# The samples' mean moved behind eight products of the next half unit, and a low part ahead of a weight sum at one seam

## Chip, cores and metric

One core of a Trainium2 chip runs the whole program. The metric is device microseconds of one execution; the figure of a kernel is the median of several. TensorE (PE in the profile, its weight loads PEld), VectorE (DVE), ScalarE (ACT), GpSimd (POOL) and the DMA queue of SyncE (SP) each work through a list of instructions in order and wait for one another by semaphores.

## What is computed

One step of a one-layer hybrid decoder on 512 prompt tokens and 8 sequences of 8 sample tokens, with 2048 channels. `x` has 576 columns of tokens in all.

```
h = RMSNorm(x);  proj = h @ w_in            # gates, conv inputs, q, k, v, forget code
branch A: z = B * conv3(C*x_in) * silu(g_a);        a = z @ w_branch_a
branch B: S_t = diag(alpha_t) S_{t-1} + k_t^T v_t;  o_t = q_t S_t
          o = o * rsqrt(mean(o*o over the head's 512 values) + eps) * gla_norm_g
          z = o * silu(g_b);                        b = z @ w_branch_b
x = x + (sigmoid(h W_ga)*a + sigmoid(h W_gb)*b) @ w_out;   y = RMSNorm(x)
```

The mean over the head's 512 values is what the first part of the change moves.

## The kernel before, in words

Every large product is made in three passes of fp32r matmuls: high part by high part, high by low, low by high. A float32 tile is copied to its high part by ScalarE (`split_hi`, `round_hi`), and VectorE subtracts that from the tile to get the low part (`split_lo`, `subtract_lo`). The program has two stages that matter here.

**Half units.** The four heads of branch B (i = 0 to 3) are made in 80 half units, h = 0 to 79. A half unit is 128 output channels by 288 token columns: 48 matmuls of TensorE (L1621), first the 32 that use the high part of the weights, then the 16 that use the low part (`order_of`). The result stands in one of two PSUM halves, `half_bank[h % 2]`, which ScalarE reads at the head of its next turn (`save_half(h)`; counted by `half_saved`). The recurrence of a head runs beside this in small steps that tables place by the number of the half unit, 16 per head. For the step of each half unit TensorE first makes the 48 products and then the small matmuls that are due. The order is written out by hand, one loop per engine.

Four steps touch the change. `turn_v` transposes values (L1696). `level(i, l)` makes the scores of one of the levels (L1714 and L1723, at the end of the half unit); it waits for `lvl_ready`, which VectorE's `level_mult` gives, and that waits for ScalarE's `level_exp`. `mean(h, i, c)` multiplies the sums of squares `ssq` by a matrix of 1/512 (L1805), so that every partition has the mean; it writes to columns 288 and up of `half_bank[h % 2]` and waits for `ssq_ready` and for `half_saved`. After it ScalarE takes the root (`root`, L1227), and VectorE refines the inverse root and scales the outputs (`normalise`, L2009 to L2342), which counts `o_ready`.

The samples' part of the heads' outputs is c = NT = 4. Its mean stands at the end of half units 28, 44, 60 and, for the last head, 75. On TensorE half unit h begins with a wait for the `o_ready` of the mean that belongs to h - 2, since it writes to the same PSUM half. In ScalarE's turn h the order is `save_half(h - 1)`, `root`, `save_v`, `level_exp`. In VectorE's turn h, when the mean at h - 1 is a samples' one, it is `level_diff`, `level_merge`, `level_mult`, `normalise`.

**Pairs.** Behind the half units stand 76 pairs u, each of 7 products p of 24 matmuls (L1981; g = 7u + p counts them). The pieces of the weights or sums of two pieces (`add_pieces`, counted by `w_sum`) are split into a ring of three places: `split_hi(g)` on ScalarE, `split_lo(g)` on VectorE. VectorE's turn g ends what pair and product before left (`stage`), then makes the sum for product g + 3 and the low part for g + 2. In the turns named by `sum_last` the low part is first. From u = 68 (`PAIR_C`) the pairs multiply by `w_out`: the output's seam. In the first pair behind a seam the 24 matmuls of a product go by passes: eight high by high, eight with the low part of the weights (these wait for `part_lo`), eight with the low part of the other operand (these wait for `x_lo`). At this seam the other operands' high and low parts are still being made: `rest_hi` on ScalarE (L1451) and `rest_lo` on VectorE (L2788).

Of the kernel before, what the change touches and what calls it, by code (L numbers as in the profile page):

```python
# [46 lines left out]
NPROD = len(PRODUCTS)  # L47
# [48 lines left out]
def hybrid_kernel(nc, x_prompt, x_sample, state_conv, state_gla, norm_g, w_in, conv_w, w_alpha2,  # L96
# [11 lines left out]
    NT = TP // P  # L108
# [39 lines left out]
    with ctx:  # L148
# [261 lines left out]
        def head_at(h, stage):  # L410


            i, rest = (h - stage) // NHALF, (h - stage) % NHALF
            return i if rest == 0 and 0 <= i < H else None
# [10 lines left out]
        def mean_at(h):  # L425


            if head_at(h, AT_MEAN[NT] - 1) == H - 1:
                return H - 1, NT
            i, c = bit_at(h, AT_MEAN)  # L430
            return (None, 0) if (i, c) == (H - 1, NT) else (i, c)
# [1140 lines left out]
        def _(pe):  # L1572
# [38 lines left out]
            def order_of(h):  # L1611

                order = [(k, n) for k in range(KT) for n in range(len(PASSES))]
                return sorted(order, key=lambda kn: PASSES[kn[1]][0])
# [193 lines left out]
            for h in range(NH):  # L1808
                u, j = U_BODY + h // 2, h % 2
                if h >= 2:  # L1810
                    pe.wait_ge(half_saved, h - 1)
                elif h == 1:
                    pe.wait_ge(h_lo, NXT)
                i, c = mean_at(h - 2)
                if i is not None:
                    pe.wait_ge(o_ready, i * NCH + c + 1)
                if h and j == 0:
                    pe.wait_ge(hi_ready, u + 1)
                i = head_at(h - 1, AT_CHUNK[NT])
                for k, n in order_of(h)[BEFORE if h == 0 else 0:]:  # L1820
                    if i is not None and (k, n) == (1, 0):
                        sample_outputs(i)
                    if h == 0 and (k, n) == (CODE_AT, 0):
                        pe.wait_ge(h_lo, NXT)
                        forget_code(NT - 1).then_inc(code_done, 1)
                    if j == 0 and (k, PASSES[n][0]) == (0, 1):
                        pe.wait_ge(lo_ready, u + 1 + START)
                    mm = product(h, k, n)
                mm.then_inc(half_done, 1)
                i = head_at(h, AT_LOGITS)  # L1830
                if i is not None:
                    logits_of(i)
                if h == AT_MASKS:
                    pe.wait_ge(neg_part, 1)
                    pe.wait_ge(abs_done, 1)
                    for l in range(len(LEVELS)):
                        tr = nc.tensor.transpose(acc[0][:, l * P:(l + 1) * P], mask_stage[:, l * P:(l + 1) * P],
                                                 ident[:, :])
                    tr.then_inc(cst_t, 1)
                i, c = bit_at(h, AT_CHUNK[:NT])  # L1840
                if i is not None:
                    chunk(i, c)
                seq, j = bit_at(h, AT_SEQ)
                if seq is not None and j % 2 == 0:
                    pair_queries(seq, j // 2)
                i, c = bit_at(h, AT_MEAN[:NT])
                if i is not None:
                    mean(h, i, c)
                if seq is not None:
                    sample(seq, j)  # L1850
                i, n = bit_at(h, AT_KD)
                if i is not None:
                    turn_kd(i, n)
                i, m = bit_at(h, AT_V)
                if i is not None:
                    turn_v(i, m)
                i, c = mean_at(h)
                if i is not None and c == NT:
                    mean(h, i, c)
                i, l = bit_at(h, AT_LEVEL)  # L1860
                if i is not None:
                    level(i, l)
# [129 lines left out]
        def _(dve):  # L1992
# [857 lines left out]
            for u in range(NPAIR):  # L2850
                kind = kind_of(u)
                last = kind_of(u - 1) if u else "branch"
                for p in range(NPROD):
                    g = u * NPROD + p
                    v, q = (u, product_at(g - 1)) if p else (u - 1, NPROD - 1)
                    ahead = g == NPROD * (PAIR_B + 1) + 6
                    if ahead:
                        split_lo(g + 2)
                        add_pieces(g + 3)
                    if g and q >= 3:  # L2860
                        stage = (branch_a, branch_b, out_pair)[phase_of(v) - 1] if v >= PAIR_A else first[FIRST[v][0]]
                        stage(v, q)
                    sum_last = g in (NPROD * PAIR_A + 5, NPROD * PAIR_B + 5, NPROD * PAIR_C + 5)
                    behind = g == NPROD * PAIR_C - 1
                    if g and g + 3 < NG and product_at(g + 3) in (1, 2, 4, 5) and not (sum_last or behind or ahead):
                        add_pieces(g + 3)
                    if g + 2 < NG and not ahead:
                        split_lo(g + 2)
                    if sum_last:
                        add_pieces(g + 3)  # L2870
                    if behind:
                        last_made(0)
                        add_pieces(g + 3)
                    if PAIR_B <= v < PAIR_C - 1 and q >= 5:
                        made_b(v, q)
                    if g == 0:
                        dve.wait_ge(x_hi, 4)
                        x_low(3)
                    if kind == "b" and p == 0:
                        if u == 2:  # L2880
                            dve.wait_ge(c_in, 32)
                        conv_tails(u)
                        dve.wait_ge(tail_ready, FIRST[u][1] + 1)
                        if u > 4:
                            dve.wait_ge(z_out, 48 * closed_before(u))
                        conv_y(u, 0, False)
                    if kind == "b" and p in (1, 2):
                        conv_y(u, p - 1, p == 1)
                    if kind == "b" and p == 3:
                        conv_y(u, 1, True).then_inc(conv_done, 1)  # L2890
                    if kind in ("g", "o") and p >= 5:
                        close_mult(u, p - 2)
                    if last in ("g", "o") and p < 2:
                        close_mult(u - 1, p + 5)
                    if last in ("g", "o") and p == 1:
                        close_sums(u - 1)
                    for h, start in ((1, PAIR_A), (2, PAIR_B)):
                        q = SPLITS[h - 1].get(g - (start - 1) * NPROD)
                        if q is not None:
                            slot = SLOTS[h][0 if q in AHEAD[h - 1] else q]  # L2900
                            dve.wait_ge(x_hi, split_count(h - 1, q))
                            V.tensor_tensor(slot_of(slot, 1), slot_of(slot, 1, True), slot_of(slot, 0).bitcast(F32),
                                            ALU.subtract).then_inc(x_lo, 1)
                    m = u - PAIR_B
                    if 0 < m <= MADE and p == 0:
                        first_slice_lo(m - 1)
                    if 0 < m < PAIRS_B and p == 1:
                        slice_lo(u - 1, 4)
                    if 0 < m < PAIRS_B and p == 2:
                        slice_lo(u - 1, 2)  # L2910
                    for n, c in enumerate(C_LO):
                        if g - (PAIR_C - 1) * NPROD == c[0]:
                            rest_lo(n)
                    if behind:
                        last_made(1)
                    m = u - 1 - PAIR_C
                    if m >= 0 and p in (1, 3):
                        add_rows(m, p // 2)
                    if m >= 0 and p == 6 and u < NPAIR - 1:
                        weight(m, range(NT + 1), m + 1)  # L2920
                    if u == NPAIR - 1 and p == 5:
                        weight(m, LATE, m + 1)
                        dve.wait_ge(x_row_in[place(L)], 64 * (L // PLACES + 1))
                        add_last(EARLY, 0, 2, acc[1][:, 0:4 * P], 2 * L + 1)
                        weight(m, EARLY, m + 1)
                        means(EARLY, PAIRS_O, L + 1)
# [92 lines left out]
```

## Time and profile before

| | |
|---|---|
| median of 3 runs | 2431.24 us (2430.59 to 2432.46) |
| the profiled execution's own time | 2431.8 us |
| its span, first to last instruction | 2430.0 us |
| TensorE busy, weight loads busy | 2400.7 us, 2361.8 us |
| VectorE busy, ScalarE busy | 1875.5 us, 1089.1 us |

The span is what the trace covers; 1.8 us of the execution lie outside it. All windows below are in microseconds from the span's start.

### The profile page before, as it was taken

To read this page: it belongs to the slowest core of one execution; us is meant where nothing else is said; L and a number is where in the kernel's file an instruction comes from. 1 tells how busy PE (TensorE), PEld (TensorE's weight loads), DVE (VectorE), ACT (ScalarE), POOL (GpSimd) and SP (SyncE) were. 2 spreads that over 40 slices of the span, in tenths; PEclk is the share of its full clock that TensorE was granted. 3 is DMA by queue.
4 is the path that set the end of the run, shared out by engine and by line. 5 is a ranking of instruction groups with operands and counts; after the bars stand their busy time and mean duration, and the time that the engine had idled before them with its cause. 6 is when DMAs were issued, how large, how long until landed. Compare 5 with 4: busy or idle time off the path is not lost.

```text
span 2430.0 us, 43889 instructions
## 1 busy us (share of the span) xinstructions
PE 2400.7 (99%) x18015; PEld 2361.8 (97%) x18015; DVE 1875.5 (77%) x2766; ACT 1089.1 (45%) x1654; POOL 283.9 (12%) x493
## 2 busy tenths in 40 slices
PE   9999999999999999999999999999999999999996
PEld 7999999999999999999999999999999999998996
DVE  7467777676788878878878788876677778988776
ACT  5353444444443444444344344444445445445443
POOL 4002121120200000010000011100000110332111
PEclk9999999999999999999999999999999999999998
DMA  7225444353633333433443455554578769669555
GB/s 213 81 65 180 117 135 137 108 179 94 195 97 105 106 104 105 122 97 96 122 114 85 125 150 153 165 148 133 158 211 278 230 212 296 202 192 289 157 157 163
DMA packets 456248, 369.02 MB, mean 152 GB/s; under 512 B 15989, under 2 KB 425761, under 8 KB 453537
## 3 DMA queue, kind: packets, MB, share of 16 engines
q1 hardware_dynamic: 419826, 238.91, 35.7%
q0 software_dynamic: 36224, 127.32, 15.9%
q8 instruction: 143, 2.34, 0.4%
q14 instruction: 55, 0.45, 0.1%
HBM read 286.50 MB, written 79.68 MB: 151 GB/s over the span
## 4 chain that ended last, share of the span: by engine, by line
PE 93%; DVE 3%; DMA 2%; issue 1%; ACT 0%; SPq 0%; POOL 0%; DVEq 0%; POOLq 0%; ACTq 0%
PE bank L1981 37%; PE acc L1981 28%; PE acc L1621 21%; PE acc L1783 1%; PE acc L1714 1%; PE bank L1777 1%; DVE ring_lo L2105 1%; DMA x_rows<-in_x_prompt 1%; PE bank L1741 1%; PE bank L1753 1%; PE bank L1774 1%; DMA x_f<-zw_d 0%; PE bank L1696 0%; PE acc L1883 0%; PE acc L1805 0%
## 5 line engine op out<-in xcount | busy, mean ns | idle before, releaser
L2105 DVE TENSOR_TENSOR ring_lo<-pa,ring_hi 128x1024 fp32r<-128x1024 f32 x532 | 649.8, 1222 | 199.8 <-ACT ring_hi L1168 196.8
L1168 ACT ACTIVATE ring_hi<-pa 128x1024 fp32r<-128x1024 f32 x532 | 561.5, 1056 | 385.3 <-PE bank L1981 219.0
L1981 PE MATMUL bank<-act_y,ring_hi 128*128 128x288 f32 x2432 | 477.2, 295 | 1.4 <-DVE act_y L2788 1.1
L1981 PE MATMUL bank<-act_x,ring_hi 128*128 128x288 f32 x2432 | 473.9, 294 | 1.8 <-ACT act_x L1451 1.3
L1981 PE MATMUL acc<-act_x,ring_hi 128*128 128x288 f32 x2176 | 428.0, 294 | 0.0
L1981 PEld LDWEIGHTS bank<-act_x,ring_hi 128*128 128x128 f32 x2432 | 386.8, 189 | 2.8 <-ACT act_x L1451 1.8
L1981 PEld LDWEIGHTS bank<-act_y,ring_hi 128*128 128x128 f32 x2432 | 384.7, 189 | 2.4 <-DVE act_y L2788 1.6
L1621 PE MATMUL acc<-act_y,w_hi 128*128 128x288 f32 x2560 | 358.2, 297 | 0.0
L1621 PEld LDWEIGHTS acc<-act_y,w_hi 128*128 128x128 f32 x2560 | 345.4, 189 | 3.0
L1981 PEld LDWEIGHTS acc<-act_x,ring_hi 128*128 128x128 f32 x2176 | 348.0, 189 | 0.3 <-ACT part L1393 0.3
L1981 PE MATMUL bank<-act_y,ring_lo 128*128 128x288 f32 x1216 | 342.0, 295 | 1.4 <-DVE ring_lo L2105 1.4
L1981 PE MATMUL bank<-act_x,ring_lo 128*128 128x288 f32 x1216 | 342.2, 296 | 0.1
L1981 PE MATMUL acc<-act_x,ring_lo 128*128 128x288 f32 x1088 | 313.2, 296 | 0.0
L1981 PE MATMUL acc<-act_y,ring_hi 128*128 128x288 f32 x1472 | 286.0, 295 | 0.0
L1981 PEld LDWEIGHTS acc<-act_y,ring_hi 128*128 128x128 f32 x1472 | 232.3, 189 | 0.0
L1981 PEld LDWEIGHTS bank<-act_y,ring_lo 128*128 128x128 f32 x1216 | 222.8, 188 | 1.9 <-DVE ring_lo L2105 1.9
L1981 PEld LDWEIGHTS bank<-act_x,ring_lo 128*128 128x128 f32 x1216 | 222.0, 188 | 0.4 <-DVE ring_lo L2105 0.3
L1981 PE MATMUL acc<-act_y,ring_lo 128*128 128x288 f32 x736 | 205.8, 295 | 0.0
L1981 PEld LDWEIGHTS acc<-act_x,ring_lo 128*128 128x128 f32 x1088 | 201.1, 188 | 0.0
L1621 PE MATMUL acc<-act_y,w_lo 128*128 128x288 f32 x1280 | 182.9, 295 | 0.0
L1393 ACT ACTIVATE part<-acc 128x288 f32<-128x288 f32 x152 | 62.3, 410 | 261.5 <-PE acc L1981 261.4
L1621 PEld LDWEIGHTS acc<-act_y,w_lo 128*128 128x128 f32 x1280 | 174.3, 189 | 0.0
(405 smaller groups left out, 2738.1 us busy)
## 6 DMA issues: line engine op xcount, KB each, us to landing
pa<-in_w_in SPq DMA_DIRECT2D x208, 512.0 KB, 5.3
raw<-in_w_in SPq DMA_DIRECT2D x40, 1024.0 KB, 5.6
pa<-in_w_branch_a SPq DMA_DIRECT2D x32, 512.0 KB, 6.2
pa<-in_w_branch_b SPq DMA_DIRECT2D x32, 512.0 KB, 7.1
pa<-in_w_out SPq DMA_DIRECT2D x32, 512.0 KB, 7.1
states<-in_state_gla POOLq DMA_DIRECT2D x48, 256.0 KB, 3.7
out<-states POOLq DMA_DIRECT2D x48, 256.0 KB, 3.0
zt_d<-gate_tile POOLq DMA_DIRECT2D x12, 576.0 KB, 3.5
```

Source lines behind the costliest of these rows:

```text
L1168: A(ring_hi[g % RING][:, :], piece_of[src][u % 2][:, :], ACT.Copy).then_inc(part_hi, 1)
L1393: A(dst[:, :], psum_of(u)[b], ACT.Copy).then_inc(part_saved, 1)
L1621: return nc.tensor.matmul(half_bank[h % 2][:, 0:HALF], (w_hi, w_lo)[a][u % 2][:, k * P:(k + 1) * P], y_of(k, b, j), start=(k == 0 and n == ...
L1714: mm = nc.tensor.matmul(b_gram[:, a * P:(a + 1) * P], dec[:, kk, a * P:(a + 1) * P], dec[:, kk, MID + a * P:MID + (a + 1) * P], start=(kk ...
L1741: nc.tensor.matmul(b_smp[r:r + TS // 2, :], q_pad[:, a % 2, kk, b, :], state_of(2 * a + b)[:, kk, :], start=(a == 0), stop=(a == NS // 2 - 1))
L1753: mm = nc.tensor.matmul(bank[:, kk, :], kd_one[:, kk * P:(kk + 1) * P], v2[:, j // (NS // 2), :], start=True, stop=True)
L1774: nc.tensor.matmul(out, v_rows[:, b, v * P:(v + 1) * P], scores[:, b * P:(b + 1) * P], start=True, stop=(c == 0))
L1777: nc.tensor.matmul(out, s_prompt[:, kk, v * P:(v + 1) * P], qe[:, kk, b * P:(b + 1) * P], start=False, stop=(kk == KK - 1))
L1783: mm = nc.tensor.matmul(b_chunk[kk], k, v[:, :], start=(n == 0), stop=(n == 2))
L1981: mm = nc.tensor.matmul(out, (ring_hi, ring_lo)[a][r][:, k * P:(k + 1) * P], slot_of(slot, b)[:, k, :], start=(p in (0, 1, 3) and k == 0 a ...
L2105: V.tensor_tensor(ring_lo[g % RING][:, :], piece_of[source_of(g)][u % 2][:, :], ring_hi[g % RING][:, :].bitcast(F32), ALU.subtract).then_i ...
```

## The change

Part one takes the samples' mean out of the end of its half unit and puts it into the next half unit, ahead of the ninth of its 48 products. The place in PSUM, the operands and the waits are those of before: with `h - 1` for `h` the same mean goes to the same half. Part two adds g = 7 * 68 - 2 = 474 to the turns in which VectorE makes the low part (of product 476, the first of pair 68) ahead of the weight sum (for product 477).

```diff
                 i = head_at(h - 1, AT_CHUNK[NT])
+                meant = mean_at(h - 1)
                 for k, n in order_of(h)[BEFORE if h == 0 else 0:]:
                     if i is not None and (k, n) == (1, 0):
                         sample_outputs(i)
+                    if meant[0] is not None and meant[1] == NT and (k, n) == (4, 0):
+                        mean(h - 1, *meant)
...
                 if i is not None:
                     turn_v(i, m)
-                i, c = mean_at(h)
-                if i is not None and c == NT:
-                    mean(h, i, c)
                 i, l = bit_at(h, AT_LEVEL)
...
-                    sum_last = g in (NPROD * PAIR_A + 5, NPROD * PAIR_B + 5, NPROD * PAIR_C + 5)
+                    sum_last = g in (NPROD * PAIR_A + 5, NPROD * PAIR_B + 5, NPROD * PAIR_C - 2, NPROD * PAIR_C + 5)
```

## Rows read from the trace of the kernel before

**Rows 1.** The page: busy time, and the TensorE clock in 40 slices.
```profile
PE 2400.7 (99%) x18015; PEld 2361.8 (97%) x18015; DVE 1875.5 (77%) x2766; ACT 1089.1 (45%) x1654; POOL 283.9 (12%) x493
...
PEclk9999999999999999999999999999999999999998
```

**Rows 2.** The page's chain that ended last, shares of the span by engine.
```profile
PE 93%; DVE 3%; DMA 2%; issue 1%; ACT 0%; SPq 0%; POOL 0%; DVEq 0%; POOLq 0%; ACTq 0%
```

**Rows 3.** Timeline, half units 28 to 30: start, length, engine, line, [idle before].
```profile
266.78 0.60 PEld L1696 LDWEIGHTS bank<-ident,mix_tile 128*128 128x128 f32 x5
...
267.60 1.28 ACT L1227 ACT_TABLE_LOAD   x1
267.70 0.30 PEld L1805 LDWEIGHTS acc<-ssq,mean_w 128*128 128x128 f32 x2 [0.32 <-issue]
267.73 0.41 PE L1805 MATMUL acc<-ssq,mean_w 128*128 128x64 f32 x2
267.92 0.97 PEld L1714 LDWEIGHTS acc<-dec 128*128 128x128 f32 x8
...
268.90 0.31 ACT L1227 ACTIVATE rstd<-acc,eps 128x64 f32<-128x64 f32 x1
...
269.25 4.25 PEld L1621 LDWEIGHTS acc<-act_y,w_hi 128*128 128x128 f32 x32
...
272.70 0.76 DVE L2211 TENSOR_TENSOR dec<-dec,qk 128x256 f32<-128x256 f32 x2 [0.78 <-ACT dec L1301]
...
274.25 0.29 DVE L2216 TENSOR_TENSOR dec<-dec,qk 128x32 f32<-128x32 f32 x2
...
275.56 0.99 PEld L1714 LDWEIGHTS acc<-dec 128*128 128x128 f32 x8
...
276.11 0.63 DVE L2342 TENSOR_TENSOR o_c<-o_c,rstd 128x64 f32<-128x64 f32 x4
...
276.91 0.70 PEld L1621 LDWEIGHTS acc<-act_y,w_hi 128*128 128x128 f32 x5
```

**Rows 4.** Timeline of ScalarE, another mean of the next head.
```profile
315.14 1.28 ACT L1227 ACT_TABLE_LOAD   x1
320.12 0.37 ACT L1227 ACTIVATE rstd<-acc,eps 128x128 f32<-128x128 f32 x1 [3.70 <-PE acc L1805]
```

**Rows 5.** Timeline, end of half unit 75, the last head's samples' mean.
```profile
673.87 0.72 PEld L1621 LDWEIGHTS acc<-act_y,w_lo 128*128 128x128 f32 x5
...
675.28 1.28 ACT L1227 ACT_TABLE_LOAD   x1
675.38 0.30 PEld L1805 LDWEIGHTS acc<-ssq,mean_w 128*128 128x128 f32 x2 [0.79 <-issue]
...
675.59 1.50 PEld L1621 LDWEIGHTS acc<-act_y,w_hi 128*128 128x128 f32 x11
...
676.58 0.31 ACT L1227 ACTIVATE rstd<-acc,eps 128x64 f32<-128x64 f32 x1
```

**Rows 6.** Timeline, second product of the first pair: low part and its reader.
```profile
703.63 1.23 DVE L2105 TENSOR_TENSOR ring_lo<-pa,ring_hi 128x1024 fp32r<-128x1024 f32 x1 [0.50 <-ACT ring_hi L1168]
...
705.29 0.19 PEld L1981 LDWEIGHTS bank<-act_x,ring_lo 128*128 128x128 f32 x1
```

**Rows 7.** Timeline at the output's seam, products 476 and 477.
```profile
2217.25 1.22 DVE L2115 TENSOR_TENSOR pa<-pa,pa 128x1024 f32<-128x1024 f32 x1
...
2218.39 1.22 DVE L2105 TENSOR_TENSOR ring_lo<-pa,ring_hi 128x1024 fp32r<-128x1024 f32 x1
...
2219.52 0.45 DVE L2788 TENSOR_TENSOR act_y<-part,act_y 128x288 fp32r<-128x288 f32 x1
2219.65 1.10 PEld L1981 LDWEIGHTS bank<-act_y,ring_lo 128*128 128x128 f32 x8 [1.29 <-DVE ring_lo L2105]
...
2221.91 0.44 ACT L1451 ACTIVATE act_x<-x_f 128x288 fp32r<-128x288 f32 x1 [2.35 <-DVEq L2720]
...
2222.40 0.30 PEld L1981 LDWEIGHTS bank<-act_x,ring_hi 128*128 128x128 f32 x2 [0.59 <-ACT act_x L1451]
```

## The prediction

> **What bounds the kernel.** I read the page first: TensorE is busy 99% of the span at full clock in all but the last of 40 slices [rows 1], and the chain that ended last is TensorE for 93% [rows 2]. So a change of order counts only where TensorE stands idle, or where it makes TensorE idle. Then I read the timeline at the places of the two edits: a samples' mean that has small matmuls in front of it and behind it (half units 28, 44 and 60; one stands in [rows 3], the other two lie 140.07 and 280.14 us later and have the same durations and the same idle time), the last head's, which stands alone between two half units [rows 5], and the seam [rows 7]. What to look for each time: who is idle before an instruction, and what the engine that gave the release had been doing.
>
> **What the mean's old place costs.** In half unit 28 the transposes' loads end at 267.38, the mean's load begins at 267.70 after 0.32 us idle, and the level's at 267.92 [rows 3]. The idle time is the wait for ScalarE's copy of the half just made. The mean itself takes 267.92 - 267.70 = 0.22 us. Removing it brings the level, and with it half unit 29, forward by 267.92 - 267.38 = 0.54 us; 0.22 us come back inside half unit 29. Alone that is 0.32 us gained. At half unit 75 the loads of the products end at 674.59, and the next half unit begins at 675.59 [rows 5]: 1.00 us less 0.21 us for the mean (675.38 to 675.59), 0.79 us gained.
>
> **What the new place costs.** The mean is now later, and someone waits for it. Half unit 29 would begin at 269.25 - 0.54 = 268.71. Its 32 high part products take 4.25 us, 0.133 us each [rows 3], so eight put the mean's load at 268.71 + 1.06 = 269.77. From the load's start to the matmul's end is 0.44 us (267.70 to 268.14), and for a release from one engine to another I take 0.04 to 0.05 us (ScalarE's `act_x` ends at 2222.35 and TensorE's load starts at 2222.40 [rows 7]): 270.25. Before, the root started at 268.90. It did not wait for the mean then: the table load from 267.60 to 268.88 stood in front of it [rows 3], and such a load does not wait for the mean, as [rows 4] show (load at 315.14, root at 320.12, 3.70 us idle between them). So the root comes 1.35 us later.
>
> ScalarE works in order. Behind the root are `save_v`, the load of the exponential's table and the four exponentials of level 5, without a gap, and VectorE's `level_mult` starts at 272.70 after 0.78 us idle for them [rows 3]. All of that is bound by ScalarE, so it moves by the whole 1.35 us: `level_mult` ends at 274.54 + 1.35 = 275.89 in place of 274.54. TensorE would come to the level of half unit 29 at 275.56 - 0.54 + 0.22 = 275.24. Before it had about 1 us to spare; now it starts at 275.89 + 0.05 = 275.94, 0.70 us idle.
>
> Behind `level_mult` on VectorE is `normalise`, back to back, ending at 276.11 + 0.63 = 276.74 before. TensorE's half unit 30 waits for it and began at 276.91 [rows 3]: only 0.17 us to spare. Now `normalise` ends at 278.09 and half unit 30 begins at 278.14 (the level would have let it begin at 275.94 + 1.35 = 277.29, so 0.85 us idle). That is 278.14 - 276.91 = **1.23 us later for each of three heads, +3.7 us**. It checks from the idle times: 0.70 + 0.85 - 0.32 = 1.23. VectorE's steps of half unit 30 start right behind `normalise`, so they move by no more than TensorE does; nothing is late a second time, and nothing in the following half units waits for anything but TensorE's own results; so nothing is made up for either. GpSimd's store of the outputs behind `normalise` moves with it and has a whole half unit until TensorE is through; nothing else of the queues is behind the mean.
>
> **The last head.** Here the root stands behind the table load until 676.56 [rows 5]. The mean would be in at 674.59 + 1.06 + 0.44 = 676.09, before that: nobody is late. The gain of 0.79 us runs until something else ends later. VectorE works without a gap from there to the first pair and starts from the root, which does not move. It gives the low part of the second product at 703.63 + 1.23 = 704.86; TensorE reads it at 705.29 [rows 6]. With 0.79 us less TensorE would want it at 704.50 and gets it at 704.91: **-0.4 us** remain.
>
> **The seam.** Before, VectorE makes the sum from 2217.25, the low part from 2218.39 to 2219.61, and TensorE, idle for 1.29 us, takes it at 2219.65. Exchanged, the low part starts at 2217.25 (its high part has long been there) and TensorE goes on at 2218.52, 1.13 us sooner. Then it needs the other operand's last low part, which VectorE gives at 2219.52 + 0.45 = 2219.97 behind both, as before: it would come at 2218.52 + 1.05 = 2219.57, waits 0.4 us, and is through at 2221.1. The next product's first pass needs ScalarE's `act_x`, 2221.91 to 2222.35, and started at 2222.40 [rows 7]. That copy is released by VectorE's chain for branch B's last sums, which stands behind sum and low part alike and takes no notice of their order. So TensorE starts at 2222.40 again: **0**. On the other side, ScalarE's high part of product 477 now starts at 2219.65 and ends at 2220.71, still before 2221.91: no loss. No DMA is released by this low part or this sum. The bounds are -1.1 us (all kept) and 0. I take 0, since the later release has its row.
>
> **Sum.** 3 x 1.23 - 0.4 + 0 = +3.3 us. The profiled execution took 2431.8 us and gives 2435.1; it was 0.6 us above the median, so the median goes from 2431.24 to **2434.5 us**, 0.14% slower. A measurement of this kernel can tell about 0.2% from no change, 4.9 us.
>
> At one place a page speaks against these rows. The Trainium skill, page "ScalarE: Activation LUTs", section "What ACT_TABLE_LOAD costs", gives a switch of the table set as about 2.66 us, a load of 1283 ns and a drain of some 1380 ns. By that ScalarE would be free for the root only at 267.60 + 2.66 = 270.26, when the moved mean is in, nobody would be held up, and the sum would be -1.4 us. The row has the load with 1.28 us, and the root 0.02 us behind it, so the page's drain is not seen here and the row decides.
>
> **Rivals.** (a) *Nobody is late*: TensorE's and VectorE's spare time takes up the later mean. Then each of three heads gains 0.32 us and the last 0.4: 2431.24 - 1.4 = 2429.9 us. For it: 1 us to spare at the level. Against it: 0.17 us to spare at half unit 30. It decides if the root moves by under 0.2 us. 8%. The drain of the page named above would bring it about, and is part of this chance.
> (b) *The seam's gain stays*: as forecast, less 1.1 us: 2433.4 us. It needs `act_x` to come sooner, for which no row speaks. 6%.
> (c) *The other side, slower*: the table load waits for the mean too once the mean is not on its way. Then the root is at 270.25 + 1.30 = 271.55, each of three heads costs 1.23 + 1.30 = 2.53 us, and at the last head the root is at 676.13 + 1.30 = 677.43, 0.85 us late, so that the low part of [rows 6] comes at 705.76, +0.5 us: 7.6 + 0.5 = 8.1, 2439.3 us. It decides once the root is later by 1.9 us in place of 1.35: then three heads cost 1.8 us each, and the sum passes 4.9. Against it [rows 4]. 6%.
> (d) *The edits do nothing*: the seam's does by forecast; for the mean it would need that the wait was never there, and 0.32 and 0.79 us are in the rows. 2%.
>
> **Chances and range.** The forecast has 78%, with its own range 2433.0 to 2436.2: 1.1 to 1.35 us a head by the unknown of 0.04 to 0.12 us in each release, the last head from -0.8 to 0, and 1 us between runs. The range of all takes in (a) and (b): 2429.8 to 2436.4. Slower by over 0.2% (above 2436.1): (c) and the forecast's upper edge, 14%. Faster by over 0.2% (below 2426.4): no case reaches it, 3%. Within: 83%.
>
> **What the profile after will show.** Root (L1227) 1.3 us behind its table load in turns 29, 45 and 61, and directly behind it in turn 76; TensorE idle 0.7 us before the level (L1714) of half units 29, 45, 61, and 0.8 us before the first product of 30, 46, 62; no idle time before L1805 in these four. At the seam the 1.29 us before `ring_lo` gone down to some 0.15, 0.4 us new before the third pass, and before `act_x` 1.3 for 0.59. I am wrong if the root follows its table load at once in turn 29, or if product 477 starts sooner against the end of product 475 than before.

## The result, and the profile after

The changed kernel takes **2435.18 us** (median of 20 executions, 2433.89 to 2438.8) beside 2431.7 us of the kernel before (20 executions, 2429.68 to 2433.53): a ratio of 1.0015, 95% interval 1.0008 to 1.0021. It is 3.5 us slower. The interval leaves out 1.0, so the loss is clear of the noise; a loss of 0.2% is just inside it. Forecast were 2434.5 us and +3.3 us. The profiled execution is the fastest of its 20: 2433.89 us, span 2432.1 us, against 2431.8 and 2430.0 before. These two differ by 2.1 us only; where the other microsecond is becomes clear at the seam.

The page can't show a change of this size. TensorE stands for the same share, and the clock row is that of [rows 1]:

```profile
PE 2401.5 (99%) x18015; PEld 2362.5 (97%) x18015; DVE 1874.9 (77%) x2766; ACT 1088.9 (45%) x1654; POOL 283.6 (12%) x493
...
PEclk9999999999999999999999999999999999999998
```

The timeline of half units 28 to 30, read beside [rows 3] (start, length, engine, line, [idle before]):

```profile
266.80 0.60 PEld L1696 LDWEIGHTS bank<-ident,mix_tile 128*128 128x128 f32 x5
...
267.37 0.97 PEld L1714 LDWEIGHTS acc<-dec 128*128 128x128 f32 x8
...
267.62 1.28 ACT L1227 ACT_TABLE_LOAD   x1
...
269.75 0.32 PEld L1805 LDWEIGHTS acc<-ssq,mean_w 128*128 128x128 f32 x2
...
270.24 0.32 ACT L1227 ACTIVATE rstd<-acc,eps 128x64 f32<-128x64 f32 x1 [1.34 <-PE acc L1805]
...
271.17 1.28 ACT L1298 ACT_TABLE_LOAD   x1
...
272.47 0.63 ACT L1298 ACTIVATE dec<-dec 128x512 f32<-128x512 f32 x1
...
273.95 0.76 DVE L2211 TENSOR_TENSOR dec<-dec,qk 128x256 f32<-128x256 f32 x2 [2.58 <-ACT dec L1301]
...
275.91 0.97 PEld L1714 LDWEIGHTS acc<-dec 128*128 128x128 f32 x8 [0.60 <-issue]
275.94 1.13 PE L1714 MATMUL acc<-dec 128*128 128x128 f32 x8 [0.40 <-DVE dec L2216]
...
277.35 0.63 DVE L2342 TENSOR_TENSOR o_c<-o_c,rstd 128x64 f32<-128x64 f32 x4
...
278.05 0.56 PEld L1621 LDWEIGHTS acc<-act_y,w_hi 128*128 128x128 f32 x4 [0.73 <-issue]
```

Read it from the top. The 0.32 us idle ahead of the mean is gone, and the level follows the transposes at once. The table load starts when it did, but the root behind it now stands 1.34 us idle until TensorE's mean. From there the lateness goes down two columns: over the exponentials to `level_mult` (273.95 for 272.70) and to the level (0.60 us idle), and over `normalise` (277.35 for 276.11) to half unit 30 (0.73 us idle). Nobody was idle at these two places before. The distance from the transposes of half unit 28 to those of 44 is 407.97 - 266.80 = 141.17 us; it was 140.07: **+1.10 us a head**.

At the last head nobody waits for the mean, and the saved microsecond is partly given back before the output's second product, as [rows 5, 6] let expect:

```profile
678.79 1.28 ACT L1227 ACT_TABLE_LOAD   x1
680.09 0.31 ACT L1227 ACTIVATE rstd<-acc,eps 128x64 f32<-128x64 f32 x1
```

```profile
679.10 0.32 PEld L1805 LDWEIGHTS acc<-ssq,mean_w 128*128 128x128 f32 x2
...
707.24 1.09 PEld L1981 LDWEIGHTS bank<-act_x,ring_hi 128*128 128x128 f32 x8 [0.28 <-issue]
708.43 1.10 PEld L1981 LDWEIGHTS bank<-act_x,ring_lo 128*128 128x128 f32 x8
```

The root is directly behind its table load. From the end of half unit 75 (1.00 us ahead of the mean's load) to the low part's pass it is 708.43 - 678.10 = 30.33 us, before 705.29 - 674.59 = 30.70: -0.37 us. TensorE stands 0.28 us before the second product's first pass and takes the low part 0.10 us behind the end of that pass's loads. At this point the changed kernel is 708.43 - 705.29 = 3.14 us behind.

The seam, beside [rows 7]:

```profile
2219.34 1.22 DVE L2105 TENSOR_TENSOR ring_lo<-pa,ring_hi 128x1024 fp32r<-128x1024 f32 x1
...
2220.34 1.11 PEld L1981 LDWEIGHTS bank<-act_y,ring_hi 128*128 128x128 f32 x8
...
2220.47 1.22 DVE L2115 TENSOR_TENSOR pa<-pa,pa 128x1024 f32<-128x1024 f32 x1
...
2221.40 1.11 PEld L1981 LDWEIGHTS bank<-act_y,ring_lo 128*128 128x128 f32 x8
...
2222.45 1.11 PEld L1981 LDWEIGHTS bank<-act_y,ring_hi 128*128 128x128 f32 x8
...
2224.00 0.44 ACT L1451 ACTIVATE act_x<-x_f 128x288 fp32r<-128x288 f32 x1 [1.21 <-DVEq L2720]
...
2224.49 0.57 PEld L1981 LDWEIGHTS bank<-act_x,ring_hi 128*128 128x128 f32 x4 [0.93 <-ACT act_x L1451]
```

The 1.29 us idle before `ring_lo` are gone, and 0.93 stand before `act_x` in place of 0.59. Product 477 starts 2224.49 - 2219.34 = 5.15 us behind VectorE's first instruction of the turn; in [rows 7] it is 2222.40 - 2217.25 = 5.15 us as well. But TensorE and VectorE stand otherwise to one another: product 476 began 0.01 us behind VectorE's first before, and 1.00 us behind it now. That is the missing microsecond, and it isn't the order's doing. ScalarE's copy that opens VectorE's chain here waits for a transfer (issued by GpSimd, L987), before (first) and after (second):

```profile
2204.71 0.72 POOL L987 DMA_DIRECT2D zw_d<-y_f  x1
2208.74 1.17 ACT L1451 ACTIVATE act_y<-y_f 128x1152 fp32r<-128x1152 f32 x1 [2.46 <-DMA zw_d<-y_f]
```

```profile
2207.78 0.72 POOL L987 DMA_DIRECT2D zw_d<-y_f  x1
2210.85 1.17 ACT L1451 ACTIVATE act_y<-y_f 128x1152 fp32r<-128x1152 f32 x1 [1.49 <-DMA zw_d<-y_f]
```

4.03 us from issue to use before, 3.07 after. The issue stands equally far ahead of product 476 in both (12.55 and 12.56 us), and VectorE's first instruction of the turn equally far behind the copy (8.51 and 8.49 us), so the whole difference is the transfer's. The traces of the eleven experiments below show 2.81 to 3.26 us ten times and 4.29 once. Only the two traces with over 4 us, the kernel before and the 24-product mean with a late root, have over 1 us idle at the low part (1.29 and 1.47).

### The profile page after: what moved, and what is told of

Same layout as the page of the kernel before. It is cut to its first block, busy times and chain, and to the rows that moved or that the text cites. A ratio compares the mean times of both kernels' runs of the same rounds, so it can differ in the third digit from the quotient of the medians.

```text
span 2432.1 us, 43889 instructions
## 1 busy us (share of the span) xinstructions
PE 2401.5 (99%) x18015; PEld 2362.5 (97%) x18015; DVE 1874.9 (77%) x2766; ACT 1088.9 (45%) x1654; POOL 283.6 (12%) x493
## 4 chain that ended last, share of the span: by engine, by line
PE 94%; DVE 2%; DMA 1%; issue 1%; ACT 1%; SPq 0%; DVEq 0%; ACTq 0%
PE bank L1981 38%; PE acc L1981 29%; PE acc L1621 20%; PE acc L1714 1%; PE acc L1783 1%; PE bank L1777 1%; DMA x_rows<-in_x_prompt 1%; PE bank L1741 1%; PE bank L1753 1%; PE bank L1774 1%; DMA x_f<-zw_d 1%; DVE ring_lo L2105 0%; PE bank L1696 0%; PE acc L1883 0%; PE acc L1805 0%
```

## The experiments

Each kernel ran beside the kernel before on one chip, with 5 to 11 timed executions of its own. "Head" is the distance from the transposes of half unit 28 to those of 44 in its trace, less 140.07.

| kernel | median us | before beside it | ratio, 95% interval | head |
|---|---|---|---|---|
| mean behind 8 products only | 2435.06 | 2431.93 | 1.0012 [1.0003, 1.0021] | +1.11 |
| seam only | 2432.07 | 2431.93 | 1.0003 [0.9994, 1.0012] | 0.00 |
| both, root late | 2430.29 | 2431.93 | 0.9994 [0.9985, 1.0003] | -0.32 |
| mean behind 24 | 2449.43 | 2431.93 | 1.0070 [1.0057, 1.0082] | +4.77 |
| mean behind 4 | 2433.66 | 2432.3 | 1.0003 [0.9994, 1.0012] | +0.57 |
| mean behind 8, `normalise` first | 2432.33 | 2432.3 | 1.0000 [0.9991, 1.0009] | +0.31 |
| before, root late | 2431.64 | 2432.3 | 0.9998 [0.9989, 1.0007] | +0.06 |
| last head's mean only | 2431.55 | 2432.3 | 0.9997 [0.9988, 1.0006] | +0.06 |
| mean behind 16 | 2441.7 | 2431.71 | 1.0040 [1.0027, 1.0053] | +3.69 |
| mean behind 24, root late | 2433.19 | 2431.71 | 1.0001 [0.9992, 1.0010] | -0.29 |
| mean behind 8, root late | 2430.61 | 2431.71 | 0.9997 [0.9989, 1.0006] | -0.32 |

An interval is some 2 us to each side, so for effects under that the head's distance decides and the median only goes along. The last-head kernel leaves the mean of this head where it was and shows +0.06, so 0.06 us is not read as an effect.

**Which of the two edits.** The first runs take each alone: the diff without the last hunk, and that hunk alone.

> The first edit alone: the samples' mean behind eight products of the next half unit, the seam's order as before. Theory (the root held up by 1.35 us, two waits of TensorE per head, and a seam edit worth nothing): half unit 30 starts 1.1 us later than before, the same twice more, the last head gives back 0.4; +3.0 to +3.5 us against the kernel before, the same as with both edits. Rival (the seam's edit gives 1.0 us, as product 477 of the changed kernel's trace, 2.09 us later than before where product 476 was 3.08 later, would suggest): this one alone is +4.3 us or more.

> The second edit alone: low part of product 476 ahead of the sum for 477. Theory: the wait before the second pass of 476 (1.29 us before) goes, the wait before 477 for act_x grows by as much, 0.0 us. What moves product 477 is when the other operand's data comes back from memory, not the order. Rival: 477 starts about 1 us sooner, -1.0 us.

The mean alone gives +3.1 us, with the same two waits (0.60 and 0.74); the seam alone +0.1. Within what the times can tell, the whole loss is the mean's. At the seam with the old order, in the trace of the mean alone:

```profile
2219.12 1.22 DVE L2115 TENSOR_TENSOR pa<-pa,pa 128x1024 f32<-128x1024 f32 x1
...
2221.53 1.09 PEld L1981 LDWEIGHTS bank<-act_y,ring_lo 128*128 128x128 f32 x8 [0.33 <-DVE ring_lo L2105]
...
2224.27 1.10 PEld L1981 LDWEIGHTS bank<-act_x,ring_hi 128*128 128x128 f32 x8 [0.60 <-ACT act_x L1451]
```

Again 5.15 us from VectorE's first (2219.12) to product 477 (2224.27). It is 5.15 or 5.16 in all 13 traces of this case, three with the new order and ten with the old. The exchange moves the wait from the low part (0 to 0.51 us in eight of the ten old ones) to `act_x` (0.84 to 1.17 in the new, 0.59 to 0.61 in the old) and no more.

**Does the wait run through ScalarE's order?** In both edits together ScalarE takes the samples' root behind the exponentials:

```diff
                 i, c = mean_at(h - 1)
-                if i is not None:
+                if i is not None and c < NT:
                     root(h, i, c)
...
                     level_exp(i, l)
+                i, c = mean_at(h - 1)
+                if i is not None and c == NT:
+                    root(h, i, c)
```

> Both edits, and on ScalarE the samples' root stands behind level_exp of its turn in place of ahead of save_v. Theory: the loss is ScalarE standing in line at the root. Then the exponentials of half unit 29 come no later than before, VectorE's level_mult neither, TensorE has no idle time before the level of 29 nor before 30, and what is left is the gain: three times -0.3, -0.4 at the last head, -1.4 us against before, 4.7 us below the changed kernel. Rival (the later mean itself, or the mean inside the products, costs TensorE the time): it stays at +3 us.

Its median is 4.9 us under the changed kernel's, and the intervals of the two ratios (up to 1.0003, from 1.0008) don't touch. Its trace (its lines are 3 higher) has no idle time before the level nor before the half unit:

```profile
276.86 0.99 PEld L1717 LDWEIGHTS acc<-dec 128*128 128x128 f32 x8
277.77 0.53 PEld L1726 LDWEIGHTS acc<-dec 128*128 128x128 f32 x4
278.22 1.38 PEld L1624 LDWEIGHTS acc<-act_y,w_hi 128*128 128x128 f32 x10
```

The exponentials no longer wait for the root, and the 0.32 us that the old place of the mean cost are gained. The late root also takes two table loads of 1.28 us, its own and the exponential's, from in front of the exponentials; what that is worth alone the next run shows. The same edit on the kernel before, and with the seam's old order:

> The kernel before with one thing changed: ScalarE takes the samples' root behind the level's exponentials. It tells whether the 4.8 us between the changed kernel and the changed kernel with a late root come from the order on ScalarE alone. Theory (in the kernel before the root is granted before ScalarE needs it, so the order is worth nothing there, and the late root pays only where the mean was moved): within 0.3 us of before, 2431.6 to 2432.2; the gain of 1.4 us that the late root had over before belongs to the moved mean. Rival (the late root is itself a gain, by its 0.3 us on ScalarE ahead of the exponentials): -1 us or more here too.

> The mean behind 8 products and the root behind the level's exponentials, the output's seam as before: the version that came out fastest, without the second edit. Theory (three heads gain 0.32 us each and the last 0.4; the seam's order is worth nothing): 1.4 us under before, 2430.7 beside 2432.1. Rival (the seam's new order had a part in the 2430.3 us of both edits with the late root): 0.5 to 1 us more than that, 2431.2 to 2431.7.

On the kernel before the late root, and with it the two table loads, is worth nothing (+0.06 us a head, a median 0.7 us lower, inside the interval), so the gain belongs to the moved mean, which the late root makes harmless. The version with the old seam has the same -0.32 us a head, 1.1 us under before. Both versions with the late root have the lower median, by 1.6 and 1.1 us where 1.4 was expected, but both intervals include 1.0: faster than the changed kernel is shown, faster than the kernel before is shown by the traces only.

**How the loss grows with the place.** The same edit with 4, 16 and 24 products ahead of the mean in place of 8: `(k, n) == (2, 0)`, `(8, 0)`, `(12, 0)`.

> The samples' mean stands behind 4 products of the next half unit instead of 8; the output's seam is as before. Theory (the wait runs through ScalarE's root into the next half unit): four products less are 4 x 0.135 = 0.54 us earlier, so the root ends 0.81 us later than in the kernel before instead of 1.35, each of the three heads costs 1.23 - 0.54 = 0.69 or a little less, and with 0.4 us saved at the last head the sum is +1.4 to +1.7 us: 2433.2 to 2433.6 beside a before of 2431.9. In the trace the two waits (0.60 and 0.73 before) together shrink by about 0.54 us or more per head. Rival (the mean in the half unit costs by being there, whatever its place: an extra change of operand size or of accumulator): +3 us as with eight products.

> The first edit alone, the mean behind 24 products in place of eight, 16 x 0.133 = 2.13 us later. Theory: everything behind the root moves with it one for one, so each of three heads costs 1.12 + 2.13 = 3.25 us; at the last head the root is now held up by 1.7 us, and the low part of the second product of the first pair comes 1.3 us late: +9.8 + 1.3 = +11.1 us. Rival (a wait of fixed length, whatever the place): +3.3 us again.

> The mean behind 16 products of the next half unit, the root where it was, the output's seam as before. Theory (a wait of TensorE that grows one for one with the place of the mean, and a clock that stays full as it did after the two waits of 0.60 and 0.73 us): 8 products are 1.06 us, so the wait before the level is 0.60 + 1.06 = 1.66 us, each of three heads costs 1.11 + 1.06 = 2.17 us, the last head 0.2 us: +6.7 us, 2438.8 beside 2432.1. Rival (after a wait of 1.66 us the granted clock falls, as it did behind the 2.71 us of the mean behind 24 products, where 32 loads took 5.7 to 6.8 us in place of 4.3): 1.4 to 2.5 us more a head, +11 to +14 us, and a granted clock of 0.5 to 0.7 in the half unit behind the waits.

With 4 products a head costs 0.57, which is 1.11 - 4 x 0.135: the wait before the level is gone, the one before the half unit stays at 0.73. Its median is +1.4 us, so the loss follows the place, and it isn't the mean's being there. With 16 and 24 the waits before the level are 1.65 and 2.71 us, as worked out, but the time is +10.0 in place of +6.7 and +17.5 in place of +11.1. The first theory, waits alone, was short in both. For 16 products the rival, a clock that falls as well, was put at +11 to +14; the +10.0 lies between the two, and the granted clock decides for the rival. Windows of the 16-product kernel around the waits (busy time of PE, PEld, DVE, ACT, POOL, then the granted clock, the DMA share and GB/s):

```profile
277.00:278.00 1.00, 1.00 (x11) 1.00 (x10) 0.86 (x5) 0.00 (x0) 0.00 (x0) 1.00 0.00 0
278.00:279.00 1.00, 0.35 (x4) 0.27 (x3) 0.97 (x6) 0.00 (x0) 0.00 (x0) 1.00 0.00 0
279.00:280.00 1.00, 1.00 (x5) 1.00 (x6) 1.00 (x6) 0.10 (x1) 0.77 (x1) 0.57 0.00 0
280.00:281.00 1.00, 1.00 (x6) 1.00 (x5) 0.95 (x6) 1.00 (x2) 0.00 (x0) 0.50 0.51 131
281.00:282.00 1.00, 1.00 (x6) 1.00 (x5) 0.96 (x5) 1.00 (x1) 0.00 (x0) 0.50 0.01 0
282.00:283.00 1.00, 1.00 (x8) 1.00 (x7) 1.00 (x4) 0.39 (x1) 0.00 (x0) 0.72 0.00 0
283.00:284.00 1.00, 1.00 (x9) 1.00 (x9) 0.97 (x3) 0.00 (x0) 0.00 (x0) 1.00 0.00 0
```

```profile
276.78 0.97 PEld L1714 LDWEIGHTS acc<-dec 128*128 128x128 f32 x8 [1.65 <-issue]
...
278.93 5.81 PEld L1621 LDWEIGHTS acc<-act_y,w_hi 128*128 128x128 f32 x32 [0.73 <-issue]
```

Behind the two waits TensorE is granted 0.50, the lower of its two levels, for some three microseconds, and does 5 or 6 weight loads in one of them in place of 9. The 32 loads take 5.81 us; the changed kernel, behind waits of 0.60 and 0.73 us, needs 4.30 and has 1.00 in each window from 275 to 282. So a head costs 2.17 us of waits, as worked out, and 1.5 us of slow clock: 3.69 in the table. With 24 products it is 3.24 and 1.53 for the first head, and 5.76 in all for the second, where the clock fell already in the level's columns, behind the first wait alone:

```profile
422.35 0.97 PEld L1714 LDWEIGHTS acc<-dec 128*128 128x128 f32 x8 [2.71 <-issue]
423.24 0.82 PEld L1723 LDWEIGHTS acc<-dec 128*128 128x128 f32 x4
424.49 6.84 PEld L1621 LDWEIGHTS acc<-act_y,w_hi 128*128 128x128 f32 x32 [0.43 <-issue]
```

Four loads of L1723 took 0.82 us in place of 0.53, so TensorE came later to the half unit and waited 0.43 us there in place of 0.73.

**Is it the place or the waiting?** The mean behind 24 products, and the root late:

> The mean behind 24 products as in the slowest kernel so far (17.5 us above before), and ScalarE takes the samples' root behind the level's exponentials; the output's seam as before. Theory (the place of the mean costs nothing by itself; all of the 17.5 us are TensorE's waits for what is queued behind the root, and the clock that fell behind them): the mean is in at about 273.9 in the late root's trace, before the root at 275.05, so nobody waits and the clock stays; three heads gain 0.32 us each, and the last head, where the root does wait for the mean, loses some 1.3 us: +0.3 us, 2432.4 beside 2432.1. Rival (the mean's place among the products, or the load of its small matmuls, pulls the clock down by itself): 4 to 6 us of the loss stay, 2436 to 2438, with a granted clock under 1 behind the level.

The loss of 17.5 us shrinks to 1.5 by the medians and 0.2 by the ratio, for an expected 0.3, with 2.2 us to each side. Heads are 0.29 us shorter than before, the granted clock is 1.00 in each microsecond from 276 to 284, and what is left stands where it was expected, before the output's second product. The stretch from the end of half unit 75 to that product's low pass is 1.3 us longer than before, as expected too:

```profile
705.43 1.09 PEld L1984 LDWEIGHTS bank<-act_x,ring_hi 128*128 128x128 f32 x8 [1.92 <-issue]
706.63 1.10 PEld L1984 LDWEIGHTS bank<-act_x,ring_lo 128*128 128x128 f32 x8
```

The slow clock came from the waits and not from the mean's place among the products.

**The two waits told apart.** VectorE normalises ahead of `level_mult`, with the mean behind 8 products:

```diff
                 ic = mean_at(h - 1)
                 i, l = bit_at(h, AT_LEVEL[:-1])
-                if i is not None and ic[1] == NT:
-                    level_mult(i, l)
                 if ic[0] is not None:
                     normalise(h, *ic)
-                if i is not None and ic[1] < NT:
+                if i is not None:
                     level_mult(i, l)
```

> The mean behind 8 products as in the changed kernel, the seam as before, and on VectorE the normalisation of the samples stands ahead of the level multiplication. Theory (two waits in a row per head: 0.60 us of TensorE before the level's columns, by ScalarE's exponentials, and 0.73 us before the next half unit, by VectorE's normalisation which is queued behind the level multiplication): the second wait goes, since the normalisation no longer queues behind the multiplication; the first stays at 0.6 us or grows by the normalisation's 0.22 us. Per head +0.4 to +0.6 instead of +1.1, the sum +0.8 to +1.5 us. Rival (the next half unit waits for something else that came later as well): the 0.7 us wait before the next half unit stays, the sum stays at +3.

```profile
276.69 0.97 PEld L1714 LDWEIGHTS acc<-dec 128*128 128x128 f32 x8 [0.60 <-issue]
277.58 0.53 PEld L1723 LDWEIGHTS acc<-dec 128*128 128x128 f32 x4
278.03 2.04 PEld L1621 LDWEIGHTS acc<-act_y,w_hi 128*128 128x128 f32 x15
```

The second wait is gone, the first stays with the same 0.60, and a head costs 0.31 in place of 1.10, where 0.4 to 0.6 was expected. So half unit 30 did wait for `normalise`, through VectorE's order. The median is level with before where +0.8 to +1.5 was expected; 3 x 0.31 - 0.37 = +0.6 is inside the interval.

**The last head.** Only its mean is moved (`meant[0] == H - 1` in the condition):

> Only the last head's mean is moved (there, no next half unit waits for it); the three others and the seam are as before. Theory: -0.8 us at the end of that head, of which the wait for the low part before the second product takes a part back: -0.4 us, 2431.5 beside 2431.9, too small for the times to tell, and in the trace the stretch from the end of half unit 75 to the output's second product is shorter by 0.4 us than before. Rival (the moved mean delays the last root and the samples that the output needs): 0 or a loss, and TensorE idle before the first product of the output.

From the end of half unit 75 (1.00 us ahead of the mean's load at 676.40) to the second product's low pass its trace has 705.72 - 675.40 = 30.32 us, against 30.70 before: -0.38, the wait of 0.27 us before the second product included. The median is 0.7 us lower, which the times can't tell from nothing.

## Why the prediction was right

**The direction and the chain.** Each link was found where it was put: the table load does not wait (267.62), the root does (1.34 us idle, forecast 1.3), the exponentials and `level_mult` are late behind it, then the level, then `normalise` and half unit 30. The late root and the early `normalise` each remove the link that they should.

**The mean's new place: +1.23 forecast, +1.10 measured a head.** The term was too large by 0.1 us. "Behind the root are `save_v`, the load of the exponential's table and the four exponentials, without a gap" and "All of that is bound by ScalarE" were not quite so. In the kernel before, the first exponential waited for VectorE, which makes the differences that it reads (`level_diff`, L2182):

```profile
269.82 1.28 ACT L1298 ACT_TABLE_LOAD   x1
270.97 0.22 DVE L2182 TENSOR_TENSOR dec<-cum 128x64 f32<-128x64 f32 x1
271.22 0.63 ACT L1298 ACTIVATE dec<-dec 128x512 f32<-128x512 f32 x1
```

The load ends at 271.10, VectorE at 271.19, and the exponential starts at 271.22. With a late root on the kernel before, where no table load is in front of it, it starts at the same distance from the transposes, 4.44 us (272.70 - 268.26), and the trace names VectorE (its lines are 3 higher):

```profile
272.70 0.63 ACT L1298 ACTIVATE dec<-dec 128x512 f32<-128x512 f32 x1 [2.86 <-DVE dec L2185]
```

With the mean moved, VectorE is through at 270.64, and the exponential follows its load at once (272.45 and 272.47). So 0.1 us of the root's 1.34 only took up what VectorE had held before, and `level_mult` moved by 1.25 in place of 1.35. Hence 0.60 and 0.73 us idle for a forecast 0.70 and 0.85.

**The last head: -0.4 forecast, -0.37 measured.** The size held; one step on the way was told too simply. VectorE does not work "without a gap" to the low part: [rows 6] show it 0.50 us idle for ScalarE's high part, and after the change it is again. From the root to the low part it is 27.05 us before (676.58 to 703.63) and 27.06 after (680.09 to 707.15), so the whole chain hangs on the root, as forecast.

**The seam: 0 forecast, 0 measured.** The reason held: product 477 hangs on `act_x`, whose chain does not care for the order. What lies between was misread. The 1.29 us idle in [rows 7] was taken for the seam's usual state; it belongs to an execution in which a transfer took a microsecond longer. With the new order TensorE so found its low parts ready (no wait of 0.15 or 0.4 us) and stood before `act_x` for 0.93 us, not 1.3.

**Sum.** 3 x 1.10 - 0.37 = +2.9 us from the traces, +3.3 forecast, +3.5 in the medians, +3.1 for the mean alone. The rest is within what the times can tell. That +3.3 lies so near to +3.5 is in part luck: three heads were put 0.4 us too high in all, and the medians stand 0.6 us above the sum of the traces. Rival (a), nobody late, falls by the two waits. The root of half unit 76 stands 0.02 us behind its table load of 1.28 us, the first exponential 0.02 us behind its own, and that load 0.01 us behind the copy ahead of it, which ends at 271.16. The Trainium skill, page "ScalarE: Activation LUTs", section "What ACT_TABLE_LOAD costs", gives each switch a drain of some 1380 ns beside the load. This trace does not agree: there is no such time on either side of these loads. Rival (b) falls by the 5.15 us, rival (c) by the table load at 267.62, rival (d) by the whole.

What stays open: why the write at the seam takes 4 us in some executions and 3 in others. And the second head of the 24-product kernel lost a microsecond more to the clock than the first (6.84 us for 32 loads against 5.81), for the same wait of 2.71 us; what decides when the clock falls and how long it stays down was not tried.

## What to carry to other kernels

When a step is moved later on an engine, follow it down the in-order list of whoever consumes it: here a 0.3 us root was what four exponentials, a level and a half unit stood behind, and moving the consumer behind them took the +3.5 us away. An idle time in one trace is no bound until it is seen in a second trace, above all near a transfer; the distance between two fixed points of the chain (here 5.15 us, 13 times) is. And price a new wait of the fullest engine by its length only as long as its clock stays up.

## What the runs showed of the hardware

TensorE's clock fell within kernels (those with 16 and 24 products ahead of the mean) whose page shows it at 9 in all but the last slice. Behind waits of 1.65 and 0.73 us, with the level's loads between them, the granted clock went from 1.00 to 0.50 (1.2 GHz) for some three microseconds. Behind 2.71 and 0.73 it fell likewise in two heads; in a third it fell behind the 2.71 us alone, during the level's loads. Behind 0.60 and 0.73 it stayed at 1.00. Each of the six falls made 32 loads take 5.6 to 6.8 us in place of 4.3, so it cost 1.3 to 2.5 us, of the same size as the waits themselves. A slice of the page is 60 us here, so a 3 us fall doesn't change its digit; windows of a microsecond show it.
